# A two-model transformer kernel: order of the split, sum and row work at both ends of a feed-forward, and slab places in order of release

## The diff under test

In `ff_act` and `ff_dve` the loop over all passes is replaced by a written-out start (passes 0 and 1), a loop over the middle, and a written-out end (the last three). Slabs 2 and 5 are split at other points of the start, the third slab that was split ahead of pass 18 is split ahead of pass 17, and the next stage's first two slabs, the sums and the rows move at the end. The places of the slabs are worked out from a ring that follows the order in which places are released. For the gated MLP, two loads go to another buffer (`act_f`), start earlier, and stand first in GpSimd's list of the layer. The arithmetic stays the same.

```diff
-FF_SPLIT[LAST0 - 1] = [3 * FF_STEPS - 3, 3 * FF_STEPS - 2, 3 * FF_STEPS - 4]
+FF_SPLIT[LAST0 - 2].append(3 * FF_STEPS - 3)
+FF_SPLIT[LAST0 - 1] = [3 * FF_STEPS - 2, 3 * FF_STEPS - 4]
...
-RING_A, RING_B = (7, 4, 5, 0, 1, 2, 3, 6), (6, 7, 4, 5, 0, 1, 2, 3)
...
+_ring = _outer + [4, 5, 6, 7]
+for _l in range(LAYERS):
+    PLACE += [_ring[q % 8] for q in range(4 if _l else 0, 3 * FF_STEPS)]
+    _next = _ring[3 * FF_STEPS % 8:] + _ring[:3 * FF_STEPS % 8]
+    _order = _next[:4] + [p for p in _next[4:] if p < 6]
+    _order += [[p for p in _order if p < 4][q % 4] for q in range(n_mix(_l) - 2)]
+    PLACE += _order
+    _ring = [6, 7, 4, 5] + _order[-4:]
+    PLACE += [_ring[q % 8] for q in range(3 * FF_STEPS)]
+    _ring = _ring[3 * FF_STEPS % 8:] + _ring[:3 * FF_STEPS % 8]
...
         def ff_act(act, f):
...
+            for j in FF_HEAD[2 + f % 2:]:
+                slab_hi(act, name, j)
+            if f and f % 2 == 0:
+                post_act(act, n_in - 3, 1)
+            slab_hi(act, name, FF_SPLIT[1][0])
+            silu_act(act, pass_no(f, 0))
+            if f:
+                turn_sums_act(act, n_in, 1)
+            slab_hi(act, name, FF_SPLIT[1][1])
+            turned_hi_act(act, pass_no(f, 0))
+            silu_act(act, pass_no(f, 1))
+            turned_hi_act(act, pass_no(f, 1))
+            turn_hi_act(act, n_in, 1)
...
+            turned_hi_act(act, pass_no(f, LAST0 - 1))
+            silu_act(act, pass_no(f, LAST0))
+            slab_hi(act, name, FF_SPLIT[LAST0][0])
+            if nxt:
+                slab_hi(act, nxt, head_of(nxt)[0])
+            turned_hi_act(act, pass_no(f, LAST0))
+            post_act(act, n_out - 3, 0)
+            if nxt:
+                slab_hi(act, nxt, head_of(nxt)[1])
+            silu_act(act, pass_no(f, LAST0 + 1))
...
         def ff_dve(dve, f):
...
-                h_dve(dve, g)
-                if n == 0 and f:
-                    pre_rows_dve(dve, n_in, (1,))
...
-                if n == 1:
-                    slab_lo(dve, FFS[f], FF_SPLIT[1][0])
-                    turned_lo_dve(dve, g)
-                    turn_lo_dve(dve, n_in, 1)
-                    slab_lo(dve, FFS[f], FF_SPLIT[1][1])
...
+            h_dve(dve, pass_no(f, 0))
+            slab_lo(dve, name, FF_SPLIT[1][0])
+            if f:
+                pre_rows_dve(dve, n_in, (1,))
+            turned_lo_dve(dve, pass_no(f, 0))
+            slab_lo(dve, name, FF_SPLIT[1][1])
+            h_dve(dve, pass_no(f, 1))
+            turned_lo_dve(dve, pass_no(f, 1))
+            turn_lo_dve(dve, n_in, 1)
...
+            turned_lo_dve(dve, pass_no(f, LAST0 - 1))
+            h_dve(dve, pass_no(f, LAST0))
+            slab_lo(dve, name, FF_SPLIT[LAST0][0])
+            turned_lo_dve(dve, pass_no(f, LAST0))
+            if nxt:
+                slab_lo(dve, nxt, head_of(nxt)[0])
+            post_gain(dve, n_out - 3, 0, 0)
+            post_gain(dve, n_out - 3, 0, 1)
+            post_x(dve, n_out - 3, 0)
+            h_dve(dve, pass_no(f, LAST0 + 1))
+            if nxt:
+                slab_lo(dve, nxt, head_of(nxt)[1])
+                pre_rows_dve(dve, n_out, (0,))
+            turned_lo_dve(dve, pass_no(f, LAST0 + 1))
...
-        ws_t, ws_in = th_view(blk(4)), th_view(blk(5))
+        ws_t, ws_in = th_view(blk(4)), th_view(act_f[:, 0:4, :].rearrange('p k t -> p (k t)'))
-        w_sum, bs_b, vc_sq = blk(6), blk(7), blk(5)
+        w_sum, bs_b, vc_sq = blk(6), act_f[:, 4:8, :].rearrange('p k t -> p (k t)'), blk(5)
...
-            pool.wait_ge(S("pre_rstd"), NT * (4 + 3 * l))
+            pool.wait_ge(S("act_lo"), act_before(act_index(l - 1, 2)) + 4)
```

More of the change, by code:

```diff
@@ L206 @@
     PLACE.append(min(range(6), key=lambda p: _used_at.get(_holder(p), -1)))
-RING_A, RING_B = (7, 4, 5, 0, 1, 2, 3, 6), (6, 7, 4, 5, 0, 1, 2, 3)
[L208 to L216, removed]
+_outer = sorted(range(4), key=lambda p: _used_at[_holder(p)])
+_ring = _outer + [4, 5, 6, 7]
[8 more added lines that the diff above has]
+    _ring = _ring[3 * FF_STEPS % 8:] + _ring[:3 * FF_STEPS % 8]
+    if _l < LAYERS - 1:
+        PLACE += _ring[:4]
 BEFORE = [max((q for q in range(s) if PLACE[q] == PLACE[s]), default=None) for s in range(len(PLACE))]
@@ L826, in ff_act @@
         def ff_act(act, f):
[L827 to L849, removed]
-                if n == 0 and f:
-                    turn_sums_act(act, n_in, 1)
-                if n == LAST0 + 1 and nxt:
-                    turn_sums_act(act, n_out, 0)
-                if n == 1:
[L855 to L862, removed]
@@ new lines, in ff_act @@
+            name, nxt = FFS[f], ff_next(f)
+            n_in, n_out = ff_norm(f), ff_norm(f) + 1
+            for j in FF_HEAD[2 + f % 2:]:
[8 more added lines that the diff above has]
+            turned_hi_act(act, pass_no(f, 0))
@@ new lines, in ff_act @@
+            silu_act(act, pass_no(f, 1))
+            turned_hi_act(act, pass_no(f, 1))
+            turn_hi_act(act, n_in, 1)
+            for n in range(2, LAST0):
+                if n > 2:
+                    turned_hi_act(act, pass_no(f, n - 1))
+                for j in FF_SPLIT[n]:
+                    slab_hi(act, name, j)
+                silu_act(act, pass_no(f, n))
+            turned_hi_act(act, pass_no(f, LAST0 - 1))
+            silu_act(act, pass_no(f, LAST0))
+            slab_hi(act, name, FF_SPLIT[LAST0][0])
@@ new lines, in ff_act @@
+            if nxt:
[6 more added lines that the diff above has]
+            if nxt:
+                turn_sums_act(act, n_out, 0)
+            turned_hi_act(act, pass_no(f, LAST0 + 1))
+            silu_act(act, pass_no(f, LAST1))
+            if nxt:
+                turn_hi_act(act, n_out, 0)
@@ L864, in h_dve @@
+            turned_hi_act(act, pass_no(f, LAST1))
         def h_dve(dve, g):
@@ L876, in ff_dve @@
         def ff_dve(dve, f):
[L877 to L903, removed]
-                h_dve(dve, g)
-                if n == 0 and f:
-                    pre_rows_dve(dve, n_in, (1,))
-                if n == LAST0 + 1 and nxt:
-                    pre_rows_dve(dve, n_out, (0,))
-                if n == 1:
-                    slab_lo(dve, FFS[f], FF_SPLIT[1][0])
-                    turned_lo_dve(dve, g)
-                    turn_lo_dve(dve, n_in, 1)
-                    slab_lo(dve, FFS[f], FF_SPLIT[1][1])
[L914 to L917, removed]
@@ new lines, in ff_dve @@
+            name, nxt = FFS[f], ff_next(f)
+            n_in, n_out = ff_norm(f), ff_norm(f) + 1
+            if f % 2 == 0:
+                for j in FF_HEAD[2:]:
+                    slab_lo(dve, name, j)
+                if f:
+                    post_gain(dve, n_in - 3, 1, 0)
+                    post_gain(dve, n_in - 3, 1, 1)
+                    post_x(dve, n_in - 3, 1)
+            else:
+                post_x(dve, n_in - 3, 1)
+                slab_lo(dve, name, FF_HEAD[3])
+            h_dve(dve, pass_no(f, 0))
@@ new lines, in ff_dve @@
+            slab_lo(dve, name, FF_SPLIT[1][0])
+            if f:
+                pre_rows_dve(dve, n_in, (1,))
[4 more added lines that the diff above has]
+            turn_lo_dve(dve, n_in, 1)
+            for n in range(2, LAST0):
+                if n > 2:
+                    turned_lo_dve(dve, pass_no(f, n - 1))
+                for j in FF_SPLIT[n]:
+                    slab_lo(dve, name, j)
+                h_dve(dve, pass_no(f, n))
@@ L920, in slab_at @@
+            turned_lo_dve(dve, pass_no(f, LAST0 + 1))
+            h_dve(dve, pass_no(f, LAST1))
+            if nxt:
+                turn_lo_dve(dve, n_out, 0)
+            turned_lo_dve(dve, pass_no(f, LAST1))
         def slab_at(name, j):
@@ L2564, in _ @@
             for l in range(LAYERS):
+                if KINDS[l] == 1:
+                    gmlp_loads(pool, l)
                 gain_load(pool, 3 + 3 * l)
@@ L2568, in _ @@
                 if KINDS[l] == 1:
-                    gmlp_loads(pool, l)
                     gmlp_pool(pool)
```

## What the kernel has to compute

```python
def swiglu(h, w_in, w_out):                       # w_in 1024 x 5632, w_out 2816 x 1024
    gate, up = jnp.split(h @ w_in, 2, axis=-1)
    return (jax.nn.silu(gate) * up) @ w_out

def second_block(x, norm_g, ...):
    for i in range(4):
        g = norm_g[i]
        x = x + 0.5 * rms_norm(swiglu(rms_norm(x, g[0]), ff1_w_in[i], ff1_w_out[i]), g[1])
        h = rms_norm(x, g[2])
        m = mixer(i, h)                           # mixer_a, mixer_b, mixer_c, mixer_a
        x = x + rms_norm(m, g[3])
        x = x + 0.5 * rms_norm(swiglu(rms_norm(x, g[4]), ff2_w_in[i], ff2_w_out[i]), g[5])
    return x
```

## Where the time went without the edit

| | before |
|---|---|
| median of 3 runs | 3039.64 us (3034.31 to 3045.2) |
| profiled execution, its own time | 3039.25 us |
| its span in the profile | 3037.5 us |
| TensorE busy, matmuls | 2786.8 us (92%) |
| VectorE busy | 1608.0 us (53%) |
| ScalarE busy | 1234.9 us (41%) |
| mean granted TensorE clock | 0.959 |

### Profiler output for the unedited kernel

How to read it: one execution, slowest core, us unless ns; L and a number is a source line. 1 busy time by engine, 2 the same in 40 slices (tenths; PEclk the granted TensorE clock), 3 DMA queues, 4 the chain that set the end, 5 groups by cost and what they waited for, 6 DMA issues and landing times. The chain is left out here.

```text
span 3037.5 us, 34870 instructions
## 1 busy us (share of the span) xinstructions
PE 2786.8 (92%) x14314; PEld 2313.3 (76%) x14314; DVE 1608.0 (53%) x1731; ACT 1234.9 (41%) x1588; POOL 172.9 (6%) x278
## 2 busy tenths in 40 slices
PE   6788979999889998998998899899989989999898
PEld 6756877878668877877878787788877868796787
DVE  4883466776544544454454445455454454544444
ACT  3202245665433444343344344344443343444333
POOL 7400000000000000000000000000000000000000
PEclk8898989999999999999999999999999999999999
DMA  7432156887445434645544555454434536453552
GB/s 228 130 113 82 44 189 237 298 309 282 155 153 200 140 119 139 215 148 185 186 153 152 181 181 179 167 171 148 139 125 153 198 121 210 165 164 104 172 192 83
DMA packets 349484, 509.33 MB, mean 168 GB/s; under 512 B 14880, under 2 KB 295488, under 8 KB 349328
## 3 DMA queue, kind: packets, MB, share of 16 engines
q1 hardware_dynamic: 342960, 484.17, 47.3%
q0 software_dynamic: 5792, 20.78, 2.0%
q10 hardware_dynamic: 576, 2.20, 0.2%
HBM read 506.04 MB, written 1.05 MB: 167 GB/s over the span
## 5 line engine op out<-in xcount | busy, mean ns | idle before, releaser
L384 DVE TENSOR_TENSOR raw_r<-raw,whi 128x2048 fp32r<-128x2048 f32 x186 | 423.4, 2290 | 218.2 <-ACT whi L376 217.3
L824 ACT ACTIVATE h_hi<-psum 128x256 fp32r<-128x256 f32 x216 | 82.9, 384 | 834.7 <-PE psum L763 759.6
L376 ACT ACTIVATE whi<-raw 128x2048 fp32r<-128x2048 f32 x186 | 352.0, 1909 | 15.3 <-DMA raw<-in_w_up 7.0
L873 DVE TENSOR_TENSOR h_lo<-psum,h_hi 128x256 fp32r<-128x256 f32 x216 | 91.4, 423 | 484.7 <-ACT h_hi L824 484.7
L397 PE MATMUL psum<-whi,act_hi 128*128 128x512 f32 (+1 forms) x912 | 325.0, 356 | 14.9 <-DVE act_lo L630 13.8
L398 PE MATMUL psum<-place_lo,act_hi 128*128 128x512 f32 (+1 forms) x848 | 321.2, 379 | 0.0
L399 PE MATMUL psum<-whi,act_lo 128*128 128x512 f32 (+1 forms) x912 | 318.3, 349 | 0.0
L398 PE MATMUL psum<-raw_r,act_hi 128*128 128x512 f32 (+1 forms) x848 | 300.3, 354 | 0.0
L384 DVE TENSOR_TENSOR place_lo<-arena,place_hi 128x2048 fp32r<-128x2048 f32 x108 | 246.3, 2289 | 92.0 <-ACT place_hi L376 92.0
L397 PE MATMUL psum<-place_hi,act_hi 128*128 128x512 f32 (+1 forms) x600 | 236.7, 394 | 0.0
L399 PE MATMUL psum<-place_hi,act_lo 128*128 128x512 f32 (+1 forms) x600 | 230.5, 384 | 0.0
(11 more groups left out here) (517 smaller groups left out, 5858.2 us busy)
## 6 DMA issues: line engine op xcount, KB each, us to landing
arena<-in_ff_w_in SPq DMA_DIRECT2D x180, 512.0 KB, 5.0
raw<-in_ff_w_in SPq DMA_DIRECT2D x132, 512.0 KB, 4.9
arena<-in_ff_w_out SPq DMA_DIRECT2D x92, 512.0 KB, 4.6
raw<-in_ff_w_out SPq DMA_DIRECT2D x60, 512.0 KB, 4.5
raw<-in_w_ada SPq DMA_DIRECT2D x20, 1024.0 KB, 5.4
wlo_f<-in_ff_w_in SPq DMA_DIRECT2D x40, 512.0 KB, 5.0
raw<-in_w_gate SPq DMA_DIRECT2D x35, 512.0 KB, 4.4
raw<-in_w_up SPq DMA_DIRECT2D x35, 512.0 KB, 5.6
```

Of the source, the lines that this page charges most:

```text
L376: act.activation(hi, loaded, ACT.Copy).then_inc(S("slab_hi"), 1)
L384: dve.tensor_tensor(lo, loaded, hi.bitcast(F32), ALU.subtract).then_inc(S("slab_lo"), 1)
L824: act.activation(pair_of(turned_h[0], g), gate_up(g)[:, 0:256], ACT.Copy).then_inc(S("pass_turned_hi"), 1)
L873: dve.tensor_tensor(pair_of(turned_h[1], g), gate_up(g)[:, 0:256], pair_of(turned_h[0], g).bitcast(F32), ALU.subtract)\
```

## Measured

The edit saved 4.6% of the run time.

The changed kernel takes 2899.95 us (median of 4 runs, 2894.51 to 2902.81), against 3040.08 us for the kernel before in the same comparison: a ratio of 0.9537, with a 95% interval of 0.9515 to 0.956, so about 140 us less. Its profiled execution took 2900.42 us, with a span of 2898.6 us.

A forecast was written before the change was run, and what follows sets the result against it. TensorE was taken to bound the feed-forwards, waiting for VectorE at their starts. Terms 68 + 10 + 35 - 8 = 105 us took 3039.6 to about 2934 us, range 2900 to 2975.

The forecast's parts named there:

- VectorE's order, not its amount of work, sets the starts: At feed-forward starts, TensorE waits for VectorE, half idle on average; the order of its work counts, not its amount.
- both slabs would be loaded in time, thanks to the new places: At feed-forward starts, places given out by release should have slabs 2 and 5 loaded by their earlier splits.
- The strongest way to a slower kernel that was named: At eight starts, slabs 2 and 5 land late, ScalarE holds both products back: about 3060 us; slower at all 0.04.
- 68 us off TensorE's 73.2 us of waits for the low half of a slab: TensorE's 16 waits for a weight slab's low half: 68 of 73.2 us taken as removed by earlier splits.
- 10 us off the 26.7 us for which TensorE waited for h: Turn of h: wait partly from three slabs before one product near the end; two there instead take 10 us off.
- 35 us from the clock: At eight starts, waits pull TensorE's clock down, about 5 us lost each; some 35 of 40 us should come back.
- 8 us of new short waits: h and the sums now stand behind splits; the new short waits cost about 8 us.
- Nothing for the earlier loads of the gated mixer: Gated mixer: its loads start earlier; the prediction counted no gain for this.

## Looking back

### Why the direction was right and the time just outside the range

The main cause is the order of the splits of two weight slabs at the start of each feed-forward. With that order alone, the kernel took 2929.58 us against 3041.12 us, 3.6% less, where the whole change brings 4.6%. The prediction of 2934 us (2900 to 2975) had this cause and nearly its size. The measured 2899.95 us lies just below the range, because the sum gave the smaller terms too little, above all the waits at the ends of the feed-forwards; nearly all the misses fell on the same side.

- That VectorE's order, not its amount of work, sets the starts: right. VectorE is busy 1608.0 us before and 1606.5 us after. With the starts' order alone, TensorE's waits for a low half at the starts are gone. With the second of the two splits left where it was the kernel took 2990.18 us, and the second wait of a start stayed at 4.95 us; so each split counts by itself.
- That both slabs would be loaded in time, thanks to the new places: the loads were in time, but the places had no part in it. With the old places, the starts of the second to the eighth feed-forward (from the first SiLU to the sixth) took 41.2 to 41.7 us, as with the new ones. The strongest way to a slower kernel that was named, slabs landing late ahead of SiLU, did not come about.
- 68 us off TensorE's 73.2 us of waits for the low half of a slab: right, 67.8 us went. But the sum had no other row for the waits of the starts, and that step failed: 14 of the 16 waits of this row, 67.5 us, were at the starts of seven feed-forwards. The split is one line of code, and the view of waits keeps a row for each tile it writes. The two waits at the start of the first feed-forward stood under another tile, 9.6 us in a row of its own, weren't counted, and went too.
- 10 us off the 26.7 us for which TensorE waited for h (the product of gate and up) to transpose it: this step failed the most; all 26.7 us went. The prediction put the waits down partly to the three slabs split ahead of one product h near the end, and counted nothing for the new order around the next product or for a late load. Moving one slab alone removed 8.1 us of them (26.7 to 18.6), near the 10 us taken. The whole new end removed 19.5 us, as the next product h now stands ahead of the two splits that held it up. The last 7.2 us were one wait in the first feed-forward, which goes with the new places alone (3028.82 us against 3041.12 us): ScalarE had idled 7.03 us there for a load into a place that came free late.
- 35 us from the clock: right in size. TensorE's matmuls took 37.3 us less for the same instructions. With the starts' order alone they took 39.4 us less, with the ends alone only 5.8 us and with the places alone 5.6 us; so most of the clock's loss hung on the waits at the starts.
- 8 us of new short waits: too many. The wait for the low half of the transposed h grew by 2.1 us (from 1.5 to 3.6 us), and the other rows together by 0.4 us. In the start that was looked at, VectorE's waits for GpSimd and SiLU between the two products h fell from 3.65 to 0.84 us, which took up most of the two splits; the 1.5 us by which the second h came later cost TensorE nothing, as it was still at work.
- Nothing for the earlier loads of the gated mixer: no run has these loads alone. The stretch from the feed-forward ahead of that mixer to the next got 1.2 us shorter, in the same range as those of the three mixers that the change leaves as they are (1.2 to 1.7 us). With the moved slab alone, and these loads as before, it got 1.5 us shorter as well. So nothing of it can be told from noise.

The sum, worked out again with measured terms: 67.8 + 9.6 + 26.7 us of waits, and 37.3 us of clock, less 2.1 us, make 139.3 us; the spans differ by 138.9 us. Of the 34 us that the predicted 105 us fell short of this, the waits for h make 16.7 us, the row left out 9.6 us, the new short waits 5.9 us and the clock 2.3 us. The three parts timed alone add up as well: 3.63%, 0.79% and 0.38% make 4.80%, against 4.63% (4.40% to 4.85%) for the whole. Within these intervals the three parts account for the whole change.

The splits cost the same wherever they stand. The subtraction of a 128x2048 slab takes 2290 ns on VectorE in the mean before and 2289 ns after. The Trainium skill, in "VectorE: DVE Perf Modes", section "The TRN2 errata — SBUF-src ops pay a fixed extra latency per instruction", states (N + 151) / 0.96 ns for a float32 addition of two tensors, with 2291 ns measured at N = 2048; the trace agrees for this subtraction.

### What to carry to other kernels

Where one engine is busy throughout and falls idle only at the seams of a stage, find out which entry of another engine's list ended the wait, and move that entry ahead of work that is itself waiting for something. The mean load of that engine doesn't show this: here VectorE was 53% busy. When the row of a wait is summed up, look for the other rows with the same line: a helper that writes several tiles has a row for each. A row of many waits can hold one long wait with another cause; look at its longest before a share of the whole row is guessed.

### What the runs showed of the hardware

On top of the waits at the starts, the clock cost about half as much as they did: with the new order at the starts alone, 77.1 us of waits went, and 39.4 us of TensorE's busy time too. Not every wait costs it. In the kernel before, at the start of layer 1's second feed-forward (windows; columns as in all views of windows: length, busy us with instructions of TensorE, its weight loads, VectorE, ScalarE and GpSimd, granted clock, DMA share, GB/s):

```profile
1690.00:1700.00 10.00, 5.68 (x26) 4.24 (x24) 4.66 (x6) 4.07 (x8) 1.95 (x4) 0.99 0.82 287
1700.00:1705.00 5.00, 4.63 (x17) 3.77 (x18) 0.23 (x1) 0.03 (x1) 0.00 (x0) 0.68 0.00 0
...
1710.00:1715.00 5.00, 4.24 (x10) 3.40 (x11) 2.81 (x2) 0.08 (x1) 0.00 (x0) 0.51 0.00 0
1715.00:1720.00 5.00, 5.00 (x19) 3.91 (x19) 0.00 (x0) 0.00 (x0) 0.00 (x0) 0.81 0.00 0
...
1865.00:1875.00 10.00, 8.34 (x38) 6.51 (x37) 5.25 (x4) 2.87 (x5) 0.00 (x0) 1.00 0.06 13
```

Two waits of nearly 5 us ended at 1700.37 and 1710.76. By the end of each the clock had fallen to the lower of its two levels, 1.2 GHz; it stayed there for some us of work, so that the two windows show 0.68 and 0.51, and rose again while TensorE was busy. At the wait of 1.66 us near the end of that feed-forward (in the last window) it stayed at 1.00. In the timeline, matmuls of 512 columns at the lower level started 0.42 to 0.43 us apart, and at the upper one 0.23 us. The Trainium skill, in "TensorE: Matmul & The Clock Gate", section "Wait — 56ns, not 53.3ns?", gives 426.7 ns and 215.7 ns for back-to-back matmuls of 512 columns at the two levels. The trace agrees with the first. The second is less than the 0.23 us that the trace shows for these fp32r matmuls, each with a weight load of its own, and here the measurement decides.
